# Transposing first-stage norms by DMA from the fourth group on, seven of eight tiles during the preceding group's last pass

**Profile.** The page is one execution under the profiler, slowest core; times in us unless marked ns, Lnnn a source line. Parts: engine busy times, 40 slices in busy tenths (PEclk is TensorE's granted clock), DMA queues, the critical chain, the costliest instruction groups (busy, mean ns, idle before and its releaser), DMA issues.

```text
span 4576.2 us, 93313 instructions; the slowest of 8 cores (4562.2 to 4576.2 us)
## 1 busy us (share of the span) xinstructions
PE 4336.2 (95%) x35192; PEld 2299.5 (50%) x35192; DVE 1668.7 (36%) x2928; ACT 2723.1 (60%) x4234; POOL 329.2 (7%) x336
## 2 busy tenths in 40 slices
PE   5779999999999999999999999999999999999899
PEld 2334454555555554554555455545545554555544
DVE  4545434434224323423342333234233323422153
ACT  1346666666776755665675566557646655666722
POOL 0122211111100000000000000000000000000000
PEclk8899999999999999999999999999999999999999
DMA  8787777767983444435344533444353435444243
GB/s 243 194 178 172 177 190 177 171 166 172 226 207 133 133 141 161 132 133 179 129 132 142 177 113 132 152 155 132 130 183 127 127 138 167 122 136 148 81 159 129
DMA packets 279724, 709.32 MB, mean 155 GB/s; under 512 B 92217, under 2 KB 122169, under 8 KB 236346
## 3 DMA queue, kind: packets, MB, share of 16 engines
q1 hardware_dynamic: 276858, 663.50, 47.7%
q0 software_dynamic: 2432, 39.85, 5.5%
HBM read 641.77 MB, written 124.39 MB: 167 GB/s over the span
## 4 chain that ended last, share of the span: by engine, by line
PE 83%; ACT 6%; DVE 4%; issue 4%; DMA 2%; SPq 0%; DVEq 0%; ACTq 0%; POOL 0%; POOLq 0%
PE ps L1076 50%; PE ps L1119 19%; PE ps L1100 11%; ACT PT L1289 4%; PE ps L1241 1%; DMA Kc<-Kt 1%; DMA SV<-wall 1%; DVE nb L1434 0%; ACT PT L1286 0%; DVE sm L1419 0%; DVE sm L1420 0%; PE ps L1202 0%; PE ps L1198 0%; ACT PT L1282 0%; DMA h<-xp 0%
## 5 line engine op out<-in xcount | busy, mean ns | idle before, releaser
L1289 ACT ACTIVATE PT<-ps 128x1024 bf16<-128x1024 f32 x1792 | 1729.5, 1024 | 676.1 <-PE ps L1100 672.0
L1119 PE MATMUL ps<-Vc,PT 128*128 128x129 bf16 x16896 | 1170.0, 222 | 9.1 <-issue 4.5
L1119 PEld LDWEIGHTS ps<-Vc,PT 128*128 128x128 bf16 x16896 | 966.7, 98 | 415.0 <-issue 406.6
L1100 PE MATMUL ps<-QTh,Kc 64*128 64x512 bf16 (+3 forms) x4608 | 697.6, 365 | 97.6 <-ACT PT L1289 55.2
L1076 PE MATMUL ps<-nT,wp 128*128 128x512 bf16 x3328 | 753.3, 379 | 4.9 <-ACT U L1357 1.9
L1076 PE MATMUL ps<-wp,G 128*128 128x512 bf16 x3072 | 715.5, 384 | 19.2 <-DVE G L1704 5.6
L1076 PEld LDWEIGHTS ps<-nT,wp 128*128 128x128 bf16 x3328 | 316.6, 98 | 352.7 <-issue 7.5
L1076 PEld LDWEIGHTS ps<-wp,G 128*128 128x128 bf16 x3072 | 292.8, 99 | 344.0 <-issue 43.1
L1100 PEld LDWEIGHTS ps<-QTh,Kc 64*128 64x128 bf16 x4608 | 159.7, 94 | 560.1 <-issue 533.8
L1076 PE MATMUL ps<-G,wp 128*128 128x512 bf16 x1536 | 362.1, 381 | 41.7 <-DVE aT L1476 21.6
L1684 DVE TENSOR_TENSOR h<-ps,h 128x512 f32<-128x512 f32 x256 | 176.7, 691 | 601.0 <-PE ps L1076 601.0
(11 more groups left out here) (122 smaller groups left out, 2950.9 us busy)
## 6 DMA issues: line engine op xcount, KB each, us to landing
wp<-wb SPq DMA_DIRECT2D x294, 1024.0 KB, 6.6
Vc<-Vs SPq DMA_DIRECT2D x288, 258.0 KB, 3.9
Kc<-Kt SPq DMA_DIRECT2D x288, 256.0 KB, 3.5
h<-xp SPq DMA_DIRECT2D x96, 512.0 KB, 7.2
wb<-wall POOLq DMA_DIRECT2D x76, 512.0 KB, 8.1
Vs<-SV SPq DMA_DIRECT2D x16, 1032.0 KB, 12.3
y<-h SPq DMA_DIRECT2D x32, 512.0 KB, 3.0
nTd<-G SPq DMA_DIRECT2D x32, 256.0 KB, 7.8
```

The source lines that it names most:

```text
L1100: i = e.matmul(ps[:, 2 * j + m, c0:512], Kc[sl][m * 64:(m + 1) * 64, kl * 128:(kl + 1) * 128], QTh[qs][m * 64:(m + 1) * 64, c0:512], start ...
L1119: i = e.matmul(ps[:, bk, c:c + 129], P_[:, m, qi * 128:(qi + 1) * 128], Vc[sl][:, kl * 129:(kl + 1) * 129], start=opens, stop=last and j == 1,
L1289: i = e.activation(out=P_[:, :, c0:512], in_=ps[:, 2 * j:2 * j + 2, c0:512], func=AF.Exp, scale=0.125)
```

**Timings so far.**

- median of 3 runs: 4611.25 us (4599.82 to 4881.54)
- profiled execution: its own time, span: 4577.68 us, 4576.2 us
- spans of the 8 cores: 4562.2 to 4576.2 us
- PE busy: 4336.2 us, 95%
- ACT busy: 2723.1 us, 60%
- DVE busy: 1668.7 us, 36%
- chain that ended last: PE 83%, ACT 6%, DVE 4%, issue 4%, DMA 2%
- share of 16 DMA engines, main queue: 47.7%

**Computes.**

```
n = rms_norm(h, g_mix)                      # (B=4, S=8192, 1024)
proj = n @ w_in                             # (1024 x 7168)
q, k, v, z, g = split(proj)
a = diff_attention(rope(q), rope(k), v)     # 8 heads, two maps of 64, chunk-causal
a = rms_norm(a, g_subln) * (1 - lam_init)
sgo = spatial_gate(gelu(z))
h = h + (sigmoid(g_a) * (a @ w_a) + sigmoid(g_s) * (sgo @ w_s)) @ w_out
h = h + cross_attention(rms_norm(h), rms_norm(mem))
h = h + relu(rms_norm(h) @ w_ff1)**2 @ w_ff2
return rms_norm(h, g_final)
```

**Change tried.** From the fourth group on (FIRST_CROSS = 3) a norm tile isn't transposed by TensorE and copied to G by VectorE, but by a transposing DMA from nb to G, issued by the sync engine. It waits for the scaled norm and for the last V unit that read the tile's place in G. It takes no item of the alternation. Seven tiles (EARLY = 7) are issued during units 1 to 7 of the preceding group's last pass, the eighth after the first unit of the group's own first pass. The store of a tile to nTd, for the second stage, is put four turns later. K and Q units wait for all eight tiles instead of the last one. The functions crossbar and the branch "cross" of the sync program are in the kernel before but not used there.

```diff
+FIRST_CROSS = 3
+EARLY = 7
@@ p1_turn
         self.p1_chain(n)
-        self.transpose8("G", ("p1", n), g, b)
+        if g < FIRST_CROSS:
+            self.transpose8("G", ("p1", n), g, b)
+            if b % 2 == 0:
+                self.put("nstore", g, b)
+            return True
+
+        self.crossbar(("p1", n), self.g_free[b], "G", g, b)
         if b % 2 == 0:
-            self.put("nstore", g, b)
+            self.later(4, lambda: self.put("nstore", g, b))
+        return False
@@ p1_body
                 self.put(kind + "unit", gid, bk, prev, g, half, c, th, n)
+                if kind == "v":
+                    self.g_free[c] = ("grp", gid)
...
-                ahead = 4 if g else 2
+                ahead = (4 if g < FIRST_CROSS else EARLY) if g else 2
                 if pn == 0 and j + ahead < 8:
-                    self.p1_turn(8 * g + j + ahead)
+                    beside = self.p1_turn(8 * g + j + ahead)
                     if j + ahead + 2 < 8:
                         self.p1_chain(8 * g + j + ahead + 2)
-                    yield "item"
-                if pn == 5 and j % 2 == 1 and g + 1 < NG:
-                    nxt = 8 * (g + 1) + j // 2
-                    self.p1_turn(nxt)
+                    if beside:
+                        yield "item"
+                if pn == 5 and g + 1 < NG and (j % 2 == 1 if g + 1 < FIRST_CROSS else 7 - EARLY < j):
+                    nxt = 8 * (g + 1) + (j // 2 if g + 1 < FIRST_CROSS else j - 8 + EARLY)
+                    beside = self.p1_turn(nxt)
                     self.p1_chain(nxt + 2)
-                    yield "item"
+                    if beside:
+                        yield "item"
@@ tensor program, kunit and qunit
-                    pe.wait_ge(*of("G", g, ORDER[7]))
+                    for b in range(8):
+                        pe.wait_ge(*of("G", g, b))
```

More of the change, by code:

```diff
@@ L196, in __init__ @@
         self.p1_done = self.att_ready = 0
+        self.g_free = {}
         self.nbank = 0
```

**Effect.** The edit cost 0.80% of the run time.

| | before | after |
|---|---|---|
| median of 10 runs each | 4607.37 us | 4655.53 us |
| ratio after / before, 95% interval | | 1.0080 (1.0054 to 1.0107) |
| profiled execution: own time, span | 4577.68 us, 4576.2 us | 4638.56 us, 4637.0 us |
| granted clock of the 8 cores, mean | 0.989 to 0.991 | 0.978 to 0.988 |
| PE busy, DVE busy | 4336.2, 1668.7 us | 4360.2, 1643.3 us |

The change makes the kernel slower by 0.8%, some 37 us, where 15 us less than the 4611 us then known was forecast.

The account below looks back on a forecast made before the run. The prediction took PE to bound the stretch where the change acts (173.86 of 180 us busy). It summed 4611 - 20 for the freed slots + 5 for late loads of x = 4596 us, range 4562 to 4650.

Parts of the forecast that it names:

- A transposing DMA of the same size lands after 4.3 us; issued seven units ahead, it should be in time.: In the first stage, tiles transposed by DMA, issued some 20 us ahead, should land in time, as in the second stage.
- Seven tiles in eight slots make loads of x late and hold VectorE for up to a microsecond a tile; I take 5 us.: First-stage loads of x come late, holding VectorE up to about a microsecond for each of 35 tiles: 5 us more.
- The freed slots bring 0.4 to 0.6 us each, 16 to 24 us.: Forty first-stage items leave the alternation; their attention items run alone before the last group's second stage, 16 to 24 us saved.
- The rival named: Each transposing DMA holds all 16 engines 4.3 us, 172 us over some 800 us: 4720 us; over 2% slower: 0.09.

**Why the prediction was wrong.**

The main cause of the measured outcome is that a transposing DMA in the first stage holds the sync engine long and lands late, and that things wait for it. The kernel took 1.0080 of before, some 37 us more. In the same order, without the 40 transposing DMAs, it took 0.9999, and with plain copies of the same size in their place 1.0041: half of the loss belongs to the transposing, half to any DMA there. By the mean spans of the cores (4614.9 us with the transposing DMAs, 4561.2 without, 4573.2 with copies) it is 42 of 54 us that belong to the transposing; the changed kernel's figure is from another comparison, so the share lies somewhere between. That it is the waiting and not the load was shown by adding 40 such DMAs to the kernel before with nothing waiting on them: 4574.7 against 4569.9 us, with the DMA engines at 0.95 and no wait of TensorE for a DMA.

- **"A transposing DMA of the same size lands after 4.3 us; issued seven units ahead, it should be in time."** This is the step that failed. The 4.3 us came from the second stage, where the DMA engines are at a share of about 0.4. In the first stage, at 0.76 before, it took 9.2 us (5.0 to 17.1 on core 1), and its issue, which the sum put at nothing, held the sync engine for 2.6 us at the median and up to 11.1 us. The four nb buffers stay occupied until it lands, which the prediction had not counted at all. TensorE waited for tiles three times, for 18.5 us (core 1). The trace of before had a warning: the transposing DMAs of the attention's output, half the size, landed after 6.4 us at the median between 420 and 1085 us (core 1).
- **"Seven tiles in eight slots make loads of x late and hold VectorE for up to a microsecond a tile; I take 5 us."** The chain was the right one, and at this pace it is there without any transposing DMA: with the 40 left out, VectorE waited 17.7 us for x and TensorE 16.5 us for its one bank (core 4), and the first stage ended 8 us later than at the pace of before (mean of eight cores, 1087.5 against 1079.8 us; the mean spans show no difference, 4561.2 and 4560.4 us). What was missed is what the DMAs add to this chain. With them VectorE waited 24.6 us for x and 12.0 us for nb, in nine and four waits of up to 6.4 us, and since ScalarE stands in order before the root, TensorE stood 30.3 us for its one bank (core 1). In the first pass it was 8.14 us at once, behind two issues that had held the sync engine for 15.55 us. The stall cost the clock too: 0.51 of it was granted in the 14 us around that wait, and 0.96 against 1.00 over 745 us. With the loads of x issued by GpSimd, VectorE still waited 17.6 us for them and twice as long for nb, and the kernel took 1.021 of before, so late loads of x alone aren't the root of it.
- **"The freed slots bring 0.4 to 0.6 us each, 16 to 24 us."** Both parts were read rightly: leaving the transpositions out ended the first stage 100.6 us earlier on core 0, 2.5 us for each of 40, and the attention ran alone for 195.9 instead of 117.8 us, 1.95 us for each. But the difference of 22 us was not seen whole. Without any transposition the kernel took 0.9999 of before at the pace of the change and 0.9985 (0.9966 to 1.0004) at the pace of before, so the term is 7 us and at most 16. Without transpositions, at the pace of the change, the second stage up to the stretch with the attention alone took 3017.8 us instead of 3004.3 on core 0, and 4.5 us more as the mean of eight cores; why is open.
- **The rival named, that transposing DMAs fill the 16 engines and delay loads of keys and x until the kernel takes 4720 us,** had the side right and the mechanism wrong. Keys landed in 7.4 instead of 6.5 us (core 5) with 40 such DMAs added and nothing waiting on them, and the mean span grew by 4.8 us, with a standard error of 3.3.

Spacing the DMAs out at one tile in two units, with four units of lead, took 1.0118 of before: the loads of x were then nearly in time (3.9 us of waiting), but TensorE waited 53.4 us for tiles. So neither the slower pace with the shorter lead nor the longer lead with the faster pace cures it; the two good halves together were not tried. How the cost divides between the long issue, the occupied nb buffers and the late landing is settled in part only. The plain copies landed as late (9.1 us) with issues of 0.48 us, and in the chain of work that ended last the issues fell from 9.7% to 1.4% between 400 and 1165 us, while the time to landing stayed (6.5 and 7.2%). But the copies also have fewer packets, and more nb buffers were not tried. Part of the 4637 us of the profiled core is in the second stage, where its clock was 0.98 from 1500 to 2500 us (0.99 and 1.00 before); that isn't explained.

**What to carry to other kernels.**

Take the latency of a DMA from the stage in which it will run, at that stage's DMA share, and its issue time too; then compare the slack of everything that waits on it: the tile, the source buffer that it keeps, and what stands behind it in the issuing engine. Where engines follow one fixed order and the stages have a single PSUM bank, a few microseconds' lateness of one small step stops all of them, and the clock adds to it. Work taken off TensorE inside an alternation is worth only the difference between its slot and what its partner costs alone, here 2.5 less 1.95 us.

**What the runs showed of the hardware.**

- A transposing DMA of 256 KB between buffers on chip held the sync engine for 1.2 us at least and 2.6 to 3.9 us at the median in the busy stage, a plain copy of the same size 0.48 us. The 40 of them added 42,240 packets of under 512 bytes (134,457 against 92,217), about 1,056 each, some 250 bytes a packet.
- Landing took as long for the plain copy (9.1 us) as for the transposing DMA (9.2 us), so its length in the first stage isn't owed to the transposing.
- The DMA engines went from a share of 0.77 to 0.95 (core 5) with a change of 4.8 us in the mean span, standard error 3.3, in a kernel where nothing waited for the added DMAs.
